# Two linear-attention scans: pair products of 32 keys per column group of TensorE, in place of 128 keys

## The chip, the cores and the metric

One core of a Trainium2 chip. The metric is the device time of one launch in microseconds (us); before the change the median of three runs is 2888.83 us, from 2885.93 to 2891.46.

## What is computed

One inference step of a two-layer recurrent decoder, for 512 prompt tokens of one sequence and 32 sample tokens (8 sequences of 4) that share the weights. Each layer is a half-step feed-forward, a mixer of three branches, and a second half-step feed-forward. The first two branches (HGRN2, 4 heads of 128 channels; GLA, 4 heads of 64 channels) are gated linear scans:

```python
def gated_linear_scan(q, k, v, logf, s0):
    b = jnp.cumsum(gc, axis=2)
    diff = b[:, :, :, None, :] - b[:, :, None, :, :]
    decay = jnp.exp(jnp.where(tri[:, :, None], diff, NEG_BIG))
    att = jnp.einsum('bhtd,bhsd,bhtsd->bhts', qc, kc, decay)
    o = (jnp.einsum('bhts,bhsv->bhtv', att, vc)
         + jnp.einsum('bhtd,bhdv->bhtv', qc * jnp.exp(b), s))
```

The scores `att` of a chunk depend on query, key and a decay per channel, so they are no plain product of two matrices. The third branch (mLSTM) has one decay per head and needs no such levels.

## The kernel before

Activations lie transposed: channels on the 128 partitions, the 544 tokens (512 + 32) along the free dimension. Dense layers run as tiles of 128 output channels: `dense` (L700) does 48 matmuls of 128 x 272 tokens for a tile of 1024 input channels, three products for each piece since the weights and activations are split in two parts (`Wh`, `Wl`, made by GpSimd at L577 and L579 from what a DMA brings).

Between the dense tiles of the mixer TensorE does the *steps* of the scans. The prompt is cut in four chunks of 128 tokens (`NCH`, `CH`). For the first two branches `scan_steps` lists: `v` 0 and 1 (values to token order), `d` 0 and 1 (the diagonal of the scores, two heads each), `lv` 1 to 7 (the levels), then `k`, `u` (states) and `o`, `z` for each head. Level l treats a chunk as blocks of 2^l tokens: the products of the keys of a block's first half with the queries of its second half are the scores at that distance, and before the next level `qkt_update` (L1916) multiplies queries, keys and the running decay so that they are right for blocks of double size. So level l + 1 on TensorE needs all that VectorE does for level l, and VectorE's part needs TensorE's products.

On TensorE a step waits for VectorE and ScalarE to have done the step before (`dve_step`, `act_step`), and VectorE waits for TensorE's step (`pe_step`). What hides these waits is written by hand: `HALVES_BEHIND` gives for each step the number of half dense tiles put behind it, and `weave` puts them there. In branch 0 these numbers are 3, 3, 2, 2, 3 behind levels 1 to 5; one half tile of 1024 channels is 24 matmuls.

What the change touches:

- `d` on TensorE (L887): for each of two heads and four chunks one product of 128 keys by 128 queries into the PSUM tile `SA`, of which only the diagonal is wanted. On VectorE (L1973) one multiplication of all 1024 columns by the identity writes `att`, the zeros beside the diagonal with it. The `d` 0 step ends with four small products for the sample tokens, `sample_products` (L819), as do levels 1 and 2.
- `lv` on TensorE, levels 1 to 5: in branch 0 (L916) 16 products a level, of 128 keys by the 64 queries of the second halves; in branch 1 (L902) 8 products of 128 keys by 128 columns, two heads at once. On VectorE (L2000) four `copy_predicated`, one for each head, of 128 x 256, that put the scores where the level's mask says into `att`.
- Levels 6 and 7 (halves of 32 and 64): only the blocks that are needed, keys of one half by queries of the other (L910 in branch 0, L902 in branch 1); level 6 writes to partitions 0 to 31 and 64 to 95 in turn. VectorE copies them whole (L1996).
- `v` on VectorE (L1960): the low part of the values of the sample tokens.

An fp32 matmul shows in the trace as two passes, each with its weight load: 16 products of a level are 32 rows of PE there.

Of the kernel before, what the change touches and what calls it, by code (L numbers as in the profile page):

```python
# [22 lines left out]
ALU = mybir.AluOpType  # L23
ACT = mybir.ActivationFunctionType

P = 128
# [213 lines left out]
def build(nc, wst, xT, par_d, lb_d, const_d, lvm_d, fg_d, st_h, st_g, st_c, st_n, st_m,  # L240
          yT, p_h, p_g, p_c, p_n, s_h, s_g, s_c, s_n, s_m, x_keep):
    ctx = ExitStack()
    with ctx:
# [60 lines left out]
        att, att_at = sb("att", [P, 4, TOK])  # L304
# [116 lines left out]
        def mask(l):  # L421
            return lvm[:, (l - 1) * P:l * P]
# [7 lines left out]
        def kt(br, h):  # L430

            return h // 2 if br == 1 else h
# [265 lines left out]
        def _(pe):  # L698
# [124 lines left out]
            def state_query(L, br, h, out):  # L823
# [8 lines left out]
                return pe.matmul(out[0:SMP, :], att[0:SMP, h, SEQ:TOK], vts[0:SMP, h, :], start=False, stop=True,  # L832
# [12 lines left out]
            def step(L, s):  # L845
# [8 lines left out]
                Tk, att_ = KTOK[br], att  # L854
# [27 lines left out]
                elif kind == "d":  # L882
                    for i in range(2):
                        hh = 2 * h + i
                        for c in range(NCH):
                            cs = slice(c * CH, (c + 1) * CH)
                            mm = pe.matmul(SA[:, i, cs], K[:, kt(br, hh), cs], Q[:, hh, cs], start=True, stop=True)  # L887
                    if h == 0:
                        mm = sample_products(br)
                elif kind == "lv":  # L890
                    bs, hf = 1 << h, 1 << (h - 1)
                    for hh in range(0, HEADS, 2 if br == 1 else 1):
                        for c in range(NCH):
                            col = (hh % 2) * 256 + c * 64
                            if br == 1:

                                qs = Q[:, hh:hh + 2, c * CH:(c + 1) * CH].rearrange("p h (n b) -> p h n b", b=bs)
                                o = SA[:, hh // 2, :].rearrange("p (h n) -> p h n", h=2)
                                for s0 in range(0, CH, bs) if hf >= 32 else (0,):
                                    e, n = (s0 + hf, 1) if hf >= 32 else (CH, CH // bs)  # L900
                                    o0 = c * 64 + s0 // bs * hf
                                    mm = pe.matmul(o[s0:e, :, o0:o0 + n * hf].rearrange("p h (n b) -> p h n b", b=hf),  # L902
                                                   K[:, kt(br, hh), c * CH + s0:c * CH + e],
                                                   qs[:, :, s0 // bs:s0 // bs + n, hf:bs], start=True, stop=True)
                                continue
                            if hf >= 32:

                                for s0 in range(0, CH, bs):
                                    o0 = col + s0 // bs * hf
                                    mm = pe.matmul(SA[s0:s0 + hf, hh // 2, o0:o0 + hf],  # L910
                                                   K[:, kt(br, hh), c * CH + s0:c * CH + s0 + hf],
                                                   Q[:, hh, c * CH + s0 + hf:c * CH + s0 + bs],
                                                   start=True, stop=True)
                                continue
# [49 lines left out]
                elif kind == "den":  # L964
                    heads = [(hh, slice(hh * SMP, (hh + 1) * SMP)) for hh in range(HEADS)]
                    for hh, g in heads:
                        pe.matmul(SA[g, 0, :], ones[:, 0:SMP], att[:, hh, 0:SEQ], start=True, stop=False,
                                  skip_group_check=True)
# [8 lines left out]
                    for hh, g in heads:  # L977
                        pe.matmul(SA[g, 1, 0:SMP], ones[0:SMP, 0:SMP], att[0:SMP, hh, SEQ:TOK], start=False, stop=True,
                                  skip_group_check=True)
# [5 lines left out]
                elif kind == "o":  # L985
                    for c in range(NCH):
                        cs = slice(c * CH, (c + 1) * CH)
                        pe.matmul(SA[:, 0, cs], V[:, h, cs], att[:, h, cs], start=True, stop=(c == 0))  # L988
# [51 lines left out]
        def _(act):  # L1040
# [263 lines left out]
            def step(L, s):  # L1304
# [30 lines left out]
                elif kind == "a":  # L1335
                    act.wait_ge(d_exp, (L * HEADS + h) + 1)
                    act.activation(att[:, h, 0:SEQ], att[:, h, 0:SEQ], ACT.Exp).then_inc(e_exp, 1)
                    act.activation(att[0:SMP, h, SEQ:TOK], att[0:SMP, h, SEQ:TOK], ACT.Exp).then_inc(e_exp, 1)
# [159 lines left out]
        def _(dve):  # L1498
# [446 lines left out]
            def step(L, s):  # L1945
# [8 lines left out]
                elif kind == "v":  # L1954
                    if (br, h) == (0, 0):
                        ch.did(dve.memset(qm[:, :], 0.0))
                    dve.wait_ge(v_hi, L * 18 + (br * 2 + h) * 3 + 3)
# [13 lines left out]
                elif kind == "d":  # L1971
                    a = att[:, 2 * h:2 * h + 2, 0:SEQ].rearrange("p h (c t) -> p h c t", t=CH)
                    ch.did(TT(a, SA[:, :, :].rearrange("p h (c t) -> p h c t", t=CH),  # L1973
                              ident.unsqueeze(1).unsqueeze(1).to_broadcast([P, 2, NCH, CH]), ALU.mult))
                    if h == 0:
                        ch.did(TT(att[0:SMP, :, SEQ:TOK],
# [9 lines left out]
                elif kind == "lv":  # L1986
                    dve.sem_inc(dve_began, 1)
                    bs, hf = 1 << h, 1 << (h - 1)
                    mk = mask(h).rearrange("p (n b) -> p n b", b=bs)[:, :, hf:bs]
                    for s0 in range(0, CH if hf >= 32 else 1, bs):  # L1990

                        if hf >= 32:
# [341 lines left out]
```

## Time and profile before

| | us |
|---|---|
| runs | 2888.83, 2891.46, 2885.93 |
| the profiled execution | 2893.31 |
| its span, first to last instruction | 2891.5 |
| PE busy / PEld busy | 2853.9 / 2812.0 |
| DVE / ACT / POOL busy | 1668.8 / 951.7 / 1587.0 |

PE is TensorE's matmuls, PEld its weight loads, DVE VectorE, ACT ScalarE, POOL GpSimd. The profiled execution took 4.5 us more than the median of the runs. The mean granted clock of TensorE is 0.995 of full speed. In a timeline a row gives the start and the length in us of a run of equal instructions, the engine, the line, and in x the number of instructions; the rows of matmuls overlap, since a matmul of some 0.2 us latency is followed by the next long before it ends.

### The profile page before, as it was taken

What the parts mean: (1) busy time and instruction counts of PE and PEld (TensorE: products, weight loads), DVE (VectorE), ACT (ScalarE), POOL (GpSimd) and SP (SyncE); (2) the same over time, 40 slices, a digit from 0 to 9 for tenths busy, and PEclk for the clock granted to TensorE, in tenths of its full rate; (3) what the DMA queues carried; (4) which work ended last, traced back from release to release, by engine and by line L of the source; (5) the groups of instructions that cost most, each with busy time, mean ns of one, the idle gap of its engine ahead of it and who ended that gap; (6) DMA issues with size and microseconds to landing.
All of it is one profiled execution on the core that took longest, in us unless ns stands there. A gap on an engine that the chain in (4) does not pass through costs nothing.

```text
span 2891.5 us, 60169 instructions
## 1 busy us (share of the span) xinstructions
PE 2853.9 (99%) x23292; PEld 2812.0 (97%) x23292; DVE 1668.8 (58%) x2419; ACT 951.7 (33%) x1616; POOL 1587.0 (55%) x1466
## 2 busy tenths in 40 slices
PE   8999999999999999999999999999999999999998
PEld 7999999999999999999999999999999999999998
DVE  8664676544453578383784737755454436783745
ACT  4221233032152425251452514320412514442433
POOL 6666776556554674525455253765565546734343
PEclk9999999999999999999999999999999999999999
DMA  5796836565654654353444533364665556443532
GB/s 186 200 254 195 216 103 195 151 157 144 175 167 108 180 166 157 119 174 108 126 146 133 160 109 113 119 186 141 172 162 146 161 137 186 152 154 119 163 119 80
DMA packets 196943, 444.07 MB, mean 154 GB/s; under 512 B 13464, under 2 KB 57664, under 8 KB 195904
## 3 DMA queue, kind: packets, MB, share of 16 engines
q1 hardware_dynamic: 107360, 281.09, 30.0%
q0 software_dynamic: 40128, 125.83, 18.2%
q10 hardware_dynamic: 49248, 34.28, 4.0%
q8 instruction: 142, 2.33, 0.3%
q14 instruction: 65, 0.53, 0.1%
HBM read 422.64 MB, written 144.35 MB: 196 GB/s over the span
## 4 chain that ended last, share of the span: by engine, by line
PE 91%; DVE 3%; ACT 1%; issue 1%; POOL 1%; DMA 1%; DVEq 0%; ACTq 0%; PEld 0%; POOLq 0%; SPq 0%
PE dense L713 59%; PE SA L773 14%; PE SB L773 10%; PE SA L916 1%; PE SA L902 1%; POOL Wl L579 1%; PE SA L988 1%; PE SA L843 1%; DMA pair<-w_sums 1%; PE SA L991 1%; PE SA L887 0%; PE SA L830 0%; POOL Wh L577 0%; PE SB L995 0%; PE SA L957 0%
## 5 line engine op out<-in xcount | busy, mean ns | idle before, releaser
L579 POOL TENSOR_TENSOR Wl<-raw,Wh 128x512 fp32r<-128x512 f32 x620 | 849.9, 1371 | 51.7
L577 POOL TENSOR_SCALAR Wh<-raw 128x512 fp32r<-128x512 f32 x620 | 446.9, 721 | 719.5 <-PEq L718 476.0
L713 PE MATMUL dense<-Hh,Wh 128*128 128x272 f32 x2784 | 587.9, 292 | 12.5 <-POOLq L581 10.5
L713 PE MATMUL dense<-Hh,Wl 128*128 128x272 f32 x2784 | 576.8, 289 | 0.0
L713 PE MATMUL dense<-Hl,Wh 128*128 128x272 f32 x2784 | 575.2, 288 | 0.0
L713 PEld LDWEIGHTS dense<-Hh,Wh 128*128 128x128 f32 x2784 | 437.0, 189 | 22.6 <-issue 15.9
L713 PEld LDWEIGHTS dense<-Hl,Wh 128*128 128x128 f32 x2784 | 438.3, 189 | 0.0
L713 PEld LDWEIGHTS dense<-Hh,Wl 128*128 128x128 f32 x2784 | 435.9, 189 | 0.0
L642 POOL TENSOR_TENSOR Sl<-pair,Sh 128x512 fp32r<-128x512 f32 x120 | 172.5, 1455 | 431.8 <-ACT Sh L1078 430.7
L713 PE MATMUL dense<-Ah,Wh 128*128 128x272 f32 x1408 | 291.8, 288 | 0.8 <-DVE X L1795 0.7
L713 PE MATMUL dense<-Al,Wh 128*128 128x272 f32 x1408 | 290.6, 288 | 0.0
L713 PE MATMUL dense<-Ah,Wl 128*128 128x272 f32 x1408 | 290.4, 287 | 0.0
L713 PEld LDWEIGHTS dense<-Ah,Wh 128*128 128x128 f32 x1408 | 220.7, 188 | 1.6 <-DVE X L1795 0.9
L713 PEld LDWEIGHTS dense<-Al,Wh 128*128 128x128 f32 x1408 | 221.4, 189 | 0.0
L713 PEld LDWEIGHTS dense<-Ah,Wl 128*128 128x128 f32 x1408 | 220.1, 189 | 0.0
L1795 DVE SCALAR_TENSOR_TENSOR X<-dense,X 128x544 f32 x64 | 46.3, 725 | 296.4 <-PE dense L713 295.9
L1078 ACT ACTIVATE Sh<-pair 128x512 fp32r<-128x512 f32 x240 | 144.2, 625 | 41.5 <-PE SA L773 33.2
L1078 ACT ACTIVATE Sh<-wsum 128x512 fp32r<-128x512 f32 x180 | 113.1, 630 | 95.5 <-PE SA L773 48.0
L1570 DVE TENSOR_TENSOR Sl<-wsum,Sh 128x512 fp32r<-128x512 f32 x180 | 136.5, 759 | 0.0
L1570 DVE TENSOR_TENSOR Sl<-pair,Sh 128x512 fp32r<-128x512 f32 x120 | 102.3, 853 | 22.3 <-ACT Sh L1078 22.3
L1098 ACT ACTIVATE tmp<-SA 128x272 f32<-128x272 f32 x60 | 22.9, 381 | 269.1 <-PE SA L773 269.1
L773 PE MATMUL SA<-Mh,Sh 128*128 128x272 f32 x320 | 92.6, 289 | 3.4 <-ACT tmp L1098 3.4
(464 smaller groups left out, 6357.7 us busy)
## 6 DMA issues: line engine op xcount, KB each, us to landing
raw<-wst SPq DMA_DIRECT2D x276, 512.0 KB, 3.6
w_sums<-wst POOLq DMA_DIRECT2D x36, 1536.0 KB, 13.3
w_sums<-wst POOLq DMA_DIRECT2D x18, 2048.0 KB, 16.2
pair<-wst SPq DMA_DIRECT2D x120, 256.0 KB, 3.6
pair<-w_sums SPq DMA_DIRECT2D x60, 512.0 KB, 3.7
wsum<-w_sums SPq DMA_DIRECT2D x60, 512.0 KB, 3.6
w_sums<-w_sums POOLq DMA_DIRECT2D x12, 1536.0 KB, 8.2
wsum<-wst SPq DMA_DIRECT2D x60, 256.0 KB, 2.6
```

The costliest lines, as they stand in the source:

```text
L577: pool.tensor_scalar(Wh[:, j, cs], raw[:, j, cs], 1.0, 0.0, ALU.mult, ALU.add).then_inc(glink, 1)
L579: pool.tensor_tensor(Wl[:, j, cs], raw[:, j, cs], f32(Wh[:, j, cs]), ALU.subtract).then_inc(glink, 1)
L642: pool.tensor_tensor(Sl[:, q, :], slot(q), f32(Sh[:, q, :]), ALU.subtract).then_inc(q_lo_pool, 1)
L713: mm = pe.matmul(dps[slot][:, a, 0:HALF], w[:, ring, w0:w0 + 128], x[:, k, a * HALF:(a + 1) * HALF], start=(k == 0 and n == 0), stop=(k == ...
L773: mm = pe.matmul(out, w[:, q, k * 128:(k + 1) * 128], xs[:, k, :], start=(opens and k == 0 and m == 0), stop=(k == 3 and m == 2), skip_gro ...
L843: return pe.transpose(out, in_, idn)
L902: mm = pe.matmul(o[s0:e, :, o0:o0 + n * hf].rearrange("p h (n b) -> p h n b", b=hf), K[:, kt(br, hh), c * CH + s0:c * CH + e], qs[:, :, s0 ...
L916: mm = pe.matmul(SA[:, hh // 2, col:col + 64], K[:, kt(br, hh), c * CH:(c + 1) * CH], q, start=True, stop=True)
L988: pe.matmul(SA[:, 0, cs], V[:, h, cs], att[:, h, cs], start=True, stop=(c == 0))
L1078: act.activation(Sh[:, q, :], slot(q), ACT.Copy).then_inc(q_hi, 1)
L1570: TT(Sl[:, q, :], slot(q), f32(Sh[:, q, :]), ALU.subtract).then_inc(q_lo, 1)
L1795: STT(xs, dps[j % 2][:, :, 0:HALF], 0.5, xs, ALU.mult, ALU.add).then_inc(slot_free[j % 2], 1)
```

## The change

The scores of levels 1 to 5 and the diagonal lie within blocks of 32 tokens. So the change takes the products for 32 keys at a time: the keys 32 g to 32 g + 31 of a chunk (g from 0 to 3) are the weights, the products go to the partitions 32 g to 32 g + 31 of `SA`, and the moving operand is only the queries of the same 32 tokens (all 32 for `d`; for a level the 16 in second halves, of two heads at once in branch 1). In each step four matmuls of 32 weight columns stand where one of 128 stood. `att` is laid out anew (`attQ` by heads, `attC` by chunks, `attS` for the sample tokens); since the products no longer write zeros beside the 32 x 32 blocks, VectorE sets the 128 x 2048 of `att` to zero in the step `v` 1 of branches 0 and 1. VectorE's multiplication of the diagonal and its predicated copies are cut by the same four groups of 32 partitions, each for all heads and chunks at once. Levels 6 and 7 are written another way and issue the same matmuls. TensorE's order is otherwise as it was.

```diff
                 elif kind == "d":
-                    for i in range(2):
-                        hh = 2 * h + i
-                        for c in range(NCH):
-                            cs = slice(c * CH, (c + 1) * CH)
-                            mm = pe.matmul(SA[:, i, cs], K[:, kt(br, hh), cs], Q[:, hh, cs], start=True, stop=True)
+                    for i in range(2 * NCH):
+                        hh, c = 2 * h + i // NCH, i % NCH
+                        for g in range(0, P, 32):
+                            t = slice(c * CH + g, c * CH + g + 32)
+                            mm = pe.matmul(SA[g:g + 32, 0, 32 * i:32 * i + 32], K[:, kt(br, hh), t], Q[:, hh, t],
+                                           start=True, stop=True)
...
                 elif kind == "lv":
...
-                            q = Q[:, hh, c * CH:(c + 1) * CH].rearrange("p (n b) -> p n b", b=bs)[:, :, hf:bs]
-                            mm = pe.matmul(SA[:, hh // 2, col:col + 64], K[:, kt(br, hh), c * CH:(c + 1) * CH],
-                                           q, start=True, stop=True)
+                    n = 2 if br == 1 else 1
+                    for hh in range(0, HEADS, n):
+                        for c in range(NCH if hf < 32 else 0):
+                            for g in range(4):
+                                s0 = c * CH + 32 * g
+                                q = Q[:, hh:hh + n, s0:s0 + 32].rearrange("p h (n b) -> p h n b", b=bs)[:, :, :, hf:bs]
+                                mm = pe.matmul(o[32 * g:32 * g + 32, hh:hh + n, c, :].rearrange(
+                                    "p h (n b) -> p h n b", b=hf), K[:, kt(br, hh), s0:s0 + 32], q, start=True, stop=True)
...
                 elif kind == "v":
...
+                    if br < 2 and h == 1:
+                        ch.did(dve.memset(att[:, 0:4 * SEQ], 0.0))
                     dve.wait_ge(v_hi, L * 18 + (br * 2 + h) * 3 + 3)
...
                 elif kind == "d":
-                    a = att[:, 2 * h:2 * h + 2, 0:SEQ].rearrange("p h (c t) -> p h c t", t=CH)
-                    ch.did(TT(a, SA[:, :, :].rearrange("p h (c t) -> p h c t", t=CH),
-                              ident.unsqueeze(1).unsqueeze(1).to_broadcast([P, 2, NCH, CH]), ALU.mult))
+                    for j in range(0, P, 32):
+                        g = slice(j, j + 32)
+                        ch.did(TT(attC[g, 2 * NCH * h:2 * NCH * (h + 1), g],
+                                  SA[g, 0, 0:2 * NCH * 32].rearrange("p (c t) -> p c t", t=32),
+                                  ident[g, g].unsqueeze(1).to_broadcast([32, 2 * NCH, 32]), ALU.mult))
...
                 elif kind == "lv":
...
-                    for i in range(HEADS if hf < 32 else 0):
-                        a = att[:, i, 0:SEQ].rearrange("p (c n b) -> p c n b", c=NCH, b=bs)
-                        src = SA[:, i // 2, (i % 2) * 256:(i % 2) * 256 + 256]
-                        ch.did(dve.copy_predicated(a[:, :, :, hf:bs],
-                                                   mk.unsqueeze(1).to_broadcast([P, NCH, CH // bs, hf]),
-                                                   src.rearrange("p (c n b) -> p c n b", c=NCH, b=hf)))
+                    for j in range(4 if hf < 32 else 0):
+                        g = slice(32 * j, 32 * j + 32)
+                        ch.did(dve.copy_predicated(
+                            attC[g, :, g].rearrange("p c (n b) -> p c n b", b=bs)[:, :, :, hf:bs],
+                            mask(h)[g, g].rearrange("p (n b) -> p n b", b=bs)[:, :, hf:bs].unsqueeze(1).to_broadcast(
+                                [32, HEADS * NCH, 32 // bs, hf]),
+                            SA[g, 0, 0:HEADS * NCH * 16].rearrange("p (c n b) -> p c n b", c=HEADS * NCH, b=hf)))
```

The order of VectorE's instructions in branch 0 from the dense tile behind step `v` 0 on (L1835: the tile's gate multiplied; `vst`: values of the sample tokens; `lvm`: the masks), before:

```order
338 L1835 TENSOR_TENSOR setA<-dense,tmp 128x544
339 L1960 TENSOR_TENSOR vst<-SB,vst 32x256 x2
340 L1963 COPY colG<-SA 128x16
341 L1964 COPY colW<-SA 128x16
342 L1965 COPY colS<-SA 128x4
343 L1967 TENSOR_SCALAR const<-SA,const 128x4 x2
```

and with the change:

```order
338 L1830 TENSOR_TENSOR setA<-dense,tmp 128x544
339 L1953 MEMSET att 128x2048
340 L1957 TENSOR_TENSOR vst<-SB,vst 32x256 x2
341 L1960 COPY colG<-SA 128x16
342 L1961 COPY colW<-SA 128x16
343 L1962 COPY colS<-SA 128x4
344 L1964 TENSOR_SCALAR const<-SA,const 128x4 x2
```

The memset stands ahead of the value step's subtractions, behind the gate of the tile; all else keeps its place.

TensorE at level 1 of branch 0 (`setA` the queries, `kbuf` the keys), before:

```order
1581 L713 MATMUL dense<-Hh,Wl 128x272 x2
1582 L916 MATMUL SA<-setA,kbuf 128x64 x16
1583 L819 MATMUL SB<-setA,kbuf 32x32 x4
1584 L713 MATMUL dense<-Hh,Wh 128x272 x2
1585 L713 MATMUL dense<-Hl,Wh 128x272 x2
```

and with the change:

```order
1543 L716 MATMUL dense<-Hh,Wl 128x272 x2
1544 L903 MATMUL SA<-setA,kbuf 32x16 x64
1545 L822 MATMUL SB<-setA,kbuf 32x32 x4
1546 L716 MATMUL dense<-Hh,Wh 128x272 x2
1547 L716 MATMUL dense<-Hl,Wh 128x272 x2
```

The step holds 64 matmuls where it held 16, at the same place between the same dense tiles.

## Rows read from the trace of the kernel before

**Rows 1.** Page, part 1: busy us (share of the span) and instructions of the engines.

```profile
PE 2853.9 (99%) x23292; PEld 2812.0 (97%) x23292; DVE 1668.8 (58%) x2419; ACT 951.7 (33%) x1616; POOL 1587.0 (55%) x1466
```

**Rows 2.** Page, part 5: GpSimd's first half of splitting weights; last, its idle time.

```profile
L577 POOL TENSOR_SCALAR Wh<-raw 128x512 fp32r<-128x512 f32 x620 | 446.9, 721 | 719.5 <-PEq L718 476.0
```

**Rows 3.** Timeline of PE, branch 0, layer 0: steps d 1, level 1, level 3.

```profile
513.27 1.95 PE L887 MATMUL SA<-setA,kbuf 128*128 128x128 f32 x16
...
514.97 0.50 PE L713 MATMUL dense<-Hh,Wh 128*128 128x272 f32 x2
...
524.08 3.68 PE L916 MATMUL SA<-setA,kbuf 128*128 128x64 f32 x32
...
528.05 0.39 PE L713 MATMUL dense<-Hh,Wh 128*128 128x272 f32 x1
...
550.28 3.68 PE L916 MATMUL SA<-setA,kbuf 128*128 128x64 f32 x32
...
553.77 0.50 PE L713 MATMUL dense<-Hh,Wh 128*128 128x272 f32 x2
```

**Rows 4.** Timeline of PE: level 6 of branch 0; two products of the mLSTM's den step.

```profile
581.91 0.41 PE L713 MATMUL dense<-Hh,Wl 128*128 128x272 f32 x2
582.25 1.21 PE L910 MATMUL SA<-setA,kbuf 128*32 128x32 f32 x64
583.38 0.52 PE L713 MATMUL dense<-Hh,Wh 128*128 128x272 f32 x2
...
931.00 0.84 PE L972 MATMUL SA<-setA,nPb 128*32 128x128 f32 x24
931.65 0.24 PE L975 MATMUL SA<-qnS,ones 128*32 128x32 f32 x8
```

**Rows 5.** Lines L910, L972, L975: ns of one pass (min/median/max), first and last start us.

```profile
L910 PE MATMUL SA<-setA,kbuf x192: 196/196/270, 582.2 to 2014.4; 128*32 128x32 f32 x128, 128*64 128x64 f32 x64
...
L972 PE MATMUL SA<-setA,nPb x48: 272/273/273, 931.0 to 2354.4; 128*32 128x128 f32 x48
...
L975 PE MATMUL SA<-qnS,ones x16: 192/194/196, 931.7 to 2354.6; 128*32 128x32 f32 x16
```

**Rows 6.** Timeline of DVE and PE, branch 0: levels 3, 4 and 6, what follows each.

```profile
554.13 1.43 DVE L2000 COPY_PREDICATED att<-lvm,SA 128x256 f32<-128x256 uint8 x4 [6.22 <-PE SA L916]
555.47 1.22 DVE L1930 TENSOR_TENSOR setA<-setA 128x1024 f32<-128x1024 f32 x1
...
558.95 0.73 DVE L1937 TENSOR_TENSOR setA<-setA 128x256 f32<-128x256 f32 x1
...
559.91 3.76 PE L916 MATMUL SA<-setA,kbuf 128*128 128x64 f32 x32
...
568.65 0.39 DVE L1937 TENSOR_TENSOR setA<-setA 128x128 f32<-128x128 f32 x1
...
569.57 3.68 PE L916 MATMUL SA<-setA,kbuf 128*128 128x64 f32 x32
...
583.64 1.40 DVE L1996 COPY att<-SA 32x512 f32<-32x512 f32 x2 [2.91 <-PE SA L910]
585.07 1.23 DVE L1930 TENSOR_TENSOR setA<-setA 128x1024 f32<-128x1024 f32 x1
```

**Rows 7.** Timeline of DVE and PE, branch 0: step v 1, then step cols.

```profile
501.23 0.72 DVE L1835 TENSOR_TENSOR setA<-dense,tmp 128x544 f32<-128x544 f32 x1 [2.12 <-ACT tmp L1233]
502.38 0.86 DVE L1960 TENSOR_TENSOR vst<-SB,vst 32x256 fp32r<-32x256 f32 x2 [0.42 <-ACT vts L1332]
...
503.60 0.40 PE L843 MATMUL SA<-const,rows 4*128 4x4 f32 x5
```

**Rows 8.** Groups of instructions by line, DVE: a memset (busy us, mean ns, idle).

```profile
L1873 DVE MEMSET setB<- 64x1088 f32 x4 | 3.9, 965 | 1.4 <-DVE setB L1867 0.8 <-issue 0.6
```

**Rows 9.** Windows of 5 us around mLSTM's step un: busy us of engines, PEclk, DMA.

```profile
910.00:915.00 5.00, 5.00 (x38) 5.00 (x37) 0.00 (x0) 0.62 (x1) 0.13 (x1) 0.80 0.99 190
915.00:920.00 5.00, 5.00 (x24) 5.00 (x25) 0.86 (x4) 0.00 (x0) 3.08 (x4) 0.50 1.13 209
```

More of the change, by code:

```diff
@@ L303, in build @@
         kbuf, kbuf_at = sb("kbuf", [P, 4, TOK])
-        att, att_at = sb("att", [P, 4, TOK])
+        att, att_at = sb("att", [P, 4 * TOK])
+        attQ = att[:, 0:4 * SEQ].rearrange("p (h t) -> p h t", h=4)
+        attC = att[:, 0:4 * SEQ].rearrange("p (c t) -> p c t", t=CH)
+        attS = att[0:SMP, 4 * SEQ:4 * TOK].rearrange("p (h t) -> p h t", h=4)
         gates, gates_at = sb("gates", [P, KT, TOK])
@@ L831, in state_query @@
                               start=(b < 4), stop=(b > 4), skip_group_check=True)
-                return pe.matmul(out[0:SMP, :], att[0:SMP, h, SEQ:TOK], vts[0:SMP, h, :], start=False, stop=True,
+                return pe.matmul(out[0:SMP, :], attS[:, h, :], vts[0:SMP, h, :], start=False, stop=True,
                                  skip_group_check=True)
@@ L853, in step @@
                 Q, K, V = R0[br], KB[br], R2[br]
-                Tk, att_ = KTOK[br], att
+                Tk = KTOK[br]
                 if kind == "rows":
@@ L891, in step @@
                     bs, hf = 1 << h, 1 << (h - 1)
[L892 to L914, printed above, removed]
-                            q = Q[:, hh, c * CH:(c + 1) * CH].rearrange("p (n b) -> p n b", b=bs)[:, :, hf:bs]
-                            mm = pe.matmul(SA[:, hh // 2, col:col + 64], K[:, kt(br, hh), c * CH:(c + 1) * CH],
-                                           q, start=True, stop=True)
@@ new lines, in step @@
+                    o = SA[:, 0, 0:HEADS * NCH * 16].rearrange("p (h c b) -> p h c b", h=HEADS, c=NCH)
+                    n = 2 if br == 1 else 1
[6 more added lines that the diff above has]
+                                    "p h (n b) -> p h n b", b=hf), K[:, kt(br, hh), s0:s0 + 32], q, start=True, stop=True)
+                        for c in range(NCH if hf >= 32 else 0):
+                            for s0 in range(0, CH, bs):
+                                o0 = c * 64 + s0 // bs * hf
+                                mm = pe.matmul(SA[s0:s0 + hf, hh // 2, :].rearrange("p (h n) -> p h n", h=2)[
+                                                   :, hh % 2:hh % 2 + n, o0:o0 + hf],
+                                               K[:, kt(br, hh), c * CH + s0:c * CH + s0 + hf],
+                                               Q[:, hh:hh + n, c * CH + s0 + hf:c * CH + s0 + bs],
+                                               start=True, stop=True)
@@ L966, in step @@
                     for hh, g in heads:
-                        pe.matmul(SA[g, 0, :], ones[:, 0:SMP], att[:, hh, 0:SEQ], start=True, stop=False,
+                        pe.matmul(SA[g, 0, :], ones[:, 0:SMP], attQ[:, hh, :], start=True, stop=False,
                                   skip_group_check=True)
@@ L977, in step @@
                     for hh, g in heads:
-                        pe.matmul(SA[g, 1, 0:SMP], ones[0:SMP, 0:SMP], att[0:SMP, hh, SEQ:TOK], start=False, stop=True,
+                        pe.matmul(SA[g, 1, 0:SMP], ones[0:SMP, 0:SMP], attS[:, hh, :], start=False, stop=True,
                                   skip_group_check=True)
@@ L987, in step @@
                         cs = slice(c * CH, (c + 1) * CH)
-                        pe.matmul(SA[:, 0, cs], V[:, h, cs], att[:, h, cs], start=True, stop=(c == 0))
+                        pe.matmul(SA[:, 0, cs], V[:, h, cs], attQ[:, h, cs], start=True, stop=(c == 0))
                         if c:
@@ L2027, in step @@
                     dve.wait_ge(e_exp, (L * HEADS + h) * 2 + 2)
-                    ch.did(TT(att[:, h, 0:SEQ], att[:, h, 0:SEQ], SA[:, 1, :], ALU.mult))
-                    ch.did(TT(att[0:SMP, h, SEQ:TOK], att[0:SMP, h, SEQ:TOK], SB[0:SMP, 0, 32:64], ALU.mult))
+                    ch.did(TT(attQ[:, h, :], attQ[:, h, :], SA[:, 1, :], ALU.mult))
+                    ch.did(TT(attS[:, h, :], attS[:, h, :], SB[0:SMP, 0, 32:64], ALU.mult))
                 elif kind == "k":
```

24 lines of the change are left out of this document (11 added, 13 removed).

## The prediction

> **What bounds the kernel now.** I read the page first, then the timeline around the steps that change. TensorE is busy for 2853.9 us, 99% of the span [rows 1]. GpSimd, which prepares its weights, stood idle for 719.5 us ahead of its first split instruction, 476.0 of them waiting for TensorE to give up a weight buffer [rows 2]: it is ahead, not behind. So what is taken off TensorE's stream comes off the time, as long as VectorE still has its part of a step done when TensorE comes to the next one. Both have to be priced: TensorE's matmuls, and the wait at the next step.
>
> **What a step costs now.** A step's price is the time from its first matmul to the next dense one. Step `d` 1: 514.97 - 513.27 = 1.70 us. Level 3 of branch 0: 553.77 - 550.28 = 3.49 us. Level 1 of branch 0, with the sample products behind it: 528.05 - 524.08 = 3.97 us, so these four products add 0.48 us [rows 3]. A level of branch 1 has the same 16 passes of 128 keys by 128 columns as a `d` step, and I take 1.70 us for it. In two layers there are 10 levels of branch 0, 10 levels of branch 1 and 8 `d` steps, and 12 of these 28 carry sample products: 10 x 3.49 + 18 x 1.70 + 12 x 0.48 = 71.3 us.
>
> **What it costs after.** The 128-key level takes 3.49 us / 32 = 0.109 us for each pass [rows 3] although its moving operand has half the columns of the `d` step's, which takes about the same: 128 weight columns set that pace. The new passes have 32 weight columns and at most 32 moving ones, and there are four times as many: 128 in a level of branch 0, 64 in a level of branch 1 or a `d` step, in all 10 x 128 + 18 x 64 = 2432. How fast do they follow each other? The nearest row is level 6 of branch 0: 64 passes of 32 by 32, whose outputs go to two groups of 32 partitions in turn, with 1.21 us from the first start to the last end [rows 4]. One pass lasts 0.196 us [rows 5], so the pace is (1.21 - 0.196) / 63 = 16 ns for two groups, or 32 ns for one group's turn. In the den step four groups take turns: 24 passes of 128 columns in 0.84 us, and 8 passes of 32 columns in 0.24 us [rows 4], where one alone lasts 0.194 [rows 5]: they start (0.24 - 0.194) / 7 = 6.6 ns apart, which I call 6. If four groups overlap in the same way as two, 32 / 4 = **8 ns** a pass. I take this, since the new steps use four groups and the same 32 columns. The bounds are that 6 ns and 16 ns (level 6, the longest such row there is: 64 passes, so one that no short burst explains). To each step comes an edge: level 6 takes 583.38 - (581.91 + 0.25) = 1.22 us between the dense passes around it, 0.25 us being the turn of the last two dense ones, and 64 x 16 ns is 1.02, so 0.20 us. After: 10 x (128 x 0.008 + 0.20) = 12.2 us, 18 x (64 x 0.008 + 0.20) = 12.8 us, and the sample products, 8 passes of one group at 32 ns in 12 steps, 3.1 us. Sum 28.1 us, so TensorE saves **43.2 us**; at 16 ns it would be 22.5 + 22.0 + 3.1 = 47.6 us and a saving of 23.7.
>
> The Trainium skill, "TensorE: Matmul & The Clock Gate", section "Part 1: The HAM clock gate", says that starts of matmuls are never less than about 25 ns apart, however few columns they have. Level 6 shows 16 ns and den's eight less, with passes of different column groups, so I let the rows decide; what such a pace would make of this kernel is the third case below.
>
> **VectorE's part.** Elements per partition of the predicated copies stay the same, four copies of 256, so the work itself costs nothing more. But each copy now begins at another group of 32 partitions. Where VectorE's next instruction begins at the same partition, it starts before the last one ends: the four copies of level 3 end at 554.13 + 1.43 = 555.56, and the next begins at 555.47, 0.09 us earlier. The two copies of level 6, at partitions 0 and 64, end at 585.04, and the next one begins 0.03 us later [rows 6]. I take the difference, 0.12 to 0.13 us, for each of the four changes of group in a level: 0.5 us. The bounds are nothing (the predicated copy may not behave like the plain one) and twice that.
>
> The Trainium skill, "VectorE: DVE Perf Modes", section "Two Vector instructions with no wait between them", has the rule for this: an instruction whose operands start in another quadrant of partitions than those before it is held until they have ended, whatever its kind. By it the 0.5 us is due at predicated copies too; without it the sum would be better by the 1.4 us of the next paragraph.
>
> Who waits for this? TensorE's level 4 starts at 559.91, 0.23 us after VectorE's last instruction of level 3 (558.95 + 0.73): nothing to spare, so 0.5 us more is a stall of 0.5. Level 5 starts at 569.57, 0.53 us after level 4's end at 569.04: 0.3 to spare, a stall of 0.2 [rows 6]. Behind levels 1, 2 and 5 stand three half tiles where levels 3 and 4 have two, and a half tile is 24 dense matmuls: they cover 0.5 us, and if that cover were gone too, each would cost as much again. That the steps of TensorE become shorter takes nothing from this cover, since VectorE's part begins when TensorE's step ends. Two layers: **1.4 us**. The diagonal in four pieces is hidden by the half tile behind `d` 0 and the three behind `d` 1; two pieces of 256 columns took 0.86 us in the value step [rows 7], so four take 1.7, and if the cover were gone, it would be some tenths at each of 8 steps.
>
> **The memset.** A memset of 1088 columns took 0.965 us [rows 8], so 2048 take 1.82. In branch 0 it queues behind the gate of the tile (501.23 + 0.72 = 501.95) and ahead of the value subtractions, which now end at 502.38 + 0.86 = 503.24. TensorE's step `cols` follows at 503.60 [rows 7], so nothing hides a delay there. After: 501.95 + 1.82 + 0.86 = 504.63, **1.4 us** later in each layer, 2.8 in all. In branch 1 it falls mostly under VectorE's wait for ScalarE's split of the values, which the value step has in branch 0 too (0.42 us) [rows 7]; I take 0.2 us for both layers, between nothing and 2.8.
>
> **Sum.** 43.2 - 1.4 - 2.8 - 0.2 = 38.8 us less. Against the profiled execution's own 2893.3 that is 2854.5; the median of the runs is 4.5 us below that execution, so **2850 us**, 1.3% faster. A measurement of this kernel can tell 0.2%, some 6 us, from no change.
>
> **The rivals.**
> - *Two groups at a time, or instructions that don't come fast enough*: 16 ns a pass. For it: 64 passes are the longest row seen, and a level of branch 0 now has 128, each with a weight load, in about a microsecond; a short run like den's may live on what was queued ahead. Against it: level 6 has nothing left over at its two groups, each of which starts a pass when the last has had its 32 ns, so the row shows no limit of the stream. Time: -23.7 + 4.4 = -19.3, so 2870 us.
> - *A floor of about 25 ns between starts*: the 24 passes of den with four groups have (0.84 - 0.273) / 23 = 24.7 ns [rows 4, 5], with 128 columns. At 24.7 ns: 33.6 + 32.0 + 3.1 = 68.7 us, 2.6 saved and 4.4 of stalls, so 2891 us. Against it: 4 x 25 ns is the turn of 128 columns, as at the 0.109 us above, so columns explain it without a floor.
> - *Slower: one group at a time*. If both passes of an fp32 product, which write the same group, hold back the next group's, each pass has its turn of 32 ns: 10 x 4.30 + 18 x 2.25 + 3.1 = 86.6 us, 15.3 more than now, with the stalls 19.7: 2909 us. It decides from about 24 ns a pass on. Against it are the 16 ns of level 6, whose two groups are fp32 products with two passes each.
> - *Slower: the clock falls.* In mLSTM's step `un`, which has products of few moving columns, the granted clock goes to 0.80 and then 0.50 of full speed in two windows of 5 us [rows 9], 2.4 to 1.2 GHz, which loses 1.0 + 2.5 = 3.5 us at least. The new steps have few columns too. Were it to fall at each of the 20 levels, 70 us would be lost, and the time 2920; it turns the sum from 12 falls on. Against it: level 6 is such a step and the dense row behind it lasts 0.52 us for two passes as that behind level 3 lasts 0.50 [rows 3, 4], and the new steps last about a microsecond.
>
> That the change doesn't do what it says is excluded: the order shows 64 matmuls of 32 columns at a level, and four times 32 partitions on VectorE.
>
> **How the numbers follow.** The forecast, 2850, has 0.62; its own bounds are 2841 (6 ns, so 9.7 + 10.5 + 3.1 = 23.3 us instead of 28.1, and no stalls) to 2859 (stalls three times as long). 16 ns: 0.21. 25 ns: 0.07. One group at a time 0.06, the clock 0.04. The range takes in the first two cases with the second's stalls: 2841 to 2876. Faster 0.83 (the first two), same 0.07 (the third), slower 0.10 (the last two).
>
> **What would show it.** In the profile after: a level 3 of branch 0 with 128 passes in about 1.2 us up to the next dense matmul, a `d` 1 of 64 in about 0.7; PE's wait for VectorE ahead of `cols` up by 1.4 us a layer; 0.03 us gaps in place of overlaps between the predicated copies, and short waits of PE ahead of levels 4 and 5 in branch 0; a PEclk of 1.0 through the scans. The prediction is wrong if a level of branch 0 still takes over 2 us, if dense tiles behind a step run at half pace, or if PE's waits grow by more than 10 us.

## The result, and the profile after

| | before | the change |
|---|---|---|
| median of the runs, us | 2891.09 (7 runs) | 2875.44 (7 runs, 2869.89 to 2880.02) |
| the profiled execution / its span, us | 2893.31 / 2891.5 | 2874.27 / 2872.5 |
| mean granted clock | 0.995 | 0.993 |

The change makes the kernel faster: ratio 0.9949, 95% interval 0.9937 to 0.996, 15.6 us. The forecast was 38.8 us less. The sign was right and the time lies just inside the range, but only 40% of the gain came.

The page of the changed kernel, part 1 (busy us, share, instructions) and, of part 3, the queue that carries instructions (packets, MB, share); they answer to [rows 1]:

```profile
PE 2816.8 (98%) x25116; PEld 2770.6 (96%) x25116; DVE 1701.2 (59%) x2447; ACT 951.7 (33%) x1616; POOL 1598.6 (56%) x1466
...
q8 instruction: 157, 2.57, 0.4%
```

The same queue on the page of the kernel before:

```profile
q8 instruction: 142, 2.33, 0.3%
```

TensorE has 1824 passes more, and its busy time fell by 37 us. The span fell by 19.0 only, so TensorE stood idle for 18 us more; and its busy time holds dense matmuls at half pace, as shown below.

The timeline of PE in branch 0, layer 0: steps `d` 1, level 1 and level 3, each with the dense row behind it (start us, length us, line, passes). They answer to [rows 3]:

```profile
514.93 0.76 PE L890 MATMUL SA<-setA,kbuf 128*32 128x32 f32 x64
515.63 0.52 PE L716 MATMUL dense<-Hh,Wh 128*128 128x272 f32 x2
...
524.85 1.34 PE L903 MATMUL SA<-setA,kbuf 128*32 128x16 f32 x128
526.01 0.42 PE L822 MATMUL SB<-setA,kbuf 128*32 128x32 f32 x8
526.36 0.52 PE L716 MATMUL dense<-Hh,Wh 128*128 128x272 f32 x2
...
547.56 1.27 PE L903 MATMUL SA<-setA,kbuf 128*32 128x16 f32 x128
548.76 0.52 PE L716 MATMUL dense<-Hh,Wh 128*128 128x272 f32 x2
```

Level 3 takes 548.76 - 547.56 = 1.20 us where it took 3.49, and `d` 1 takes 0.70 for 1.70. A pass has (1.27 - 0.185) / 127 = 8.5 ns (0.185 us is the mean of one pass on that line). So the new steps cost what was forecast.

What took the gain back shows in the waits of PE (engine, tile, line <- what it waited for: us in all, times, longest us):

```profile
PE dense L716 <- issue: 8.0, 3, 3.6
PE SA L846 <- DVEq L2106: 6.0, 6, 1.8
...
PE SA L903 <- DVEq L2106: 2.1, 4, 1.0
PE SA L903 <- issue: 2.0, 1, 2.0
PE SA L890 <- issue: 1.5, 1, 1.5
...
PE SA L890 <- DVEq L2106: 0.7, 2, 0.3
```

and, in the kernel before, the row that answers to the second:

```profile
PE SA L843 <- DVEq L2109: 2.5, 4, 1.1
```

The kernel before has none of the "issue" rows here, waits in which nothing that the profile shows held TensorE: 8.0 + 2.0 + 1.5 = 11.5 us in five gaps. The second row has the steps `v` and `cols`, which share a line: the four waits of before, 2.5 us, are all at `v`; with the change two more come to it, of 1.75 and 1.76 us, at `cols`. Here is the longest gap, behind level 4, PE's timeline (in brackets the idle time and its releaser):

```profile
555.54 1.26 PE L903 MATMUL SA<-setA,kbuf 128*32 128x16 f32 x128 [0.50 <-DVEq L2106]
...
557.60 0.41 PE L716 MATMUL dense<-Hh,Wh 128*128 128x272 f32 x2
561.63 0.61 PE L716 MATMUL dense<-Hl,Wh 128*128 128x272 f32 x2 [3.62 <-issue]
562.04 0.66 PE L716 MATMUL dense<-Hh,Wl 128*128 128x272 f32 x2
...
567.65 0.41 PE L716 MATMUL dense<-Hh,Wh 128*128 128x272 f32 x2
```

Eight dense passes after the level, TensorE stops for 3.6 us in the middle of a dense tile. Then two passes last 0.66 us instead of 0.41: the clock is at half. The windows of the changed kernel (length, busy us of PE, PEld, DVE, ACT, POOL, then PEclk, DMA, GB/s), the first behind `cols`, the second behind this gap:

```profile
505.00:510.00 5.00, 4.98 (x42) 4.85 (x43) 1.40 (x7) 0.00 (x0) 0.00 (x0) 0.66 0.28 101
...
561.00:567.00 6.00, 5.37 (x24) 5.37 (x24) 2.00 (x2) 0.00 (x0) 2.35 (x2) 0.50 0.59 210
```

and of the kernel before:

```profile
505.00:510.00 5.00, 5.00 (x47) 4.88 (x47) 2.03 (x8) 0.62 (x1) 0.50 (x1) 1.00 0.35 113
...
561.00:567.00 6.00, 6.00 (x52) 6.00 (x52) 3.60 (x7) 0.00 (x0) 4.22 (x4) 1.00 0.33 90
```

In these two places the granted clock falls to its lower level, 1.2 of 2.4 GHz, right after TensorE stood idle.

**The balance of the two profiled executions.** I took each stretch of TensorE's stream apart: for a step, the time from the last dense pass ahead of it to the first behind it, and for the half tiles between, first to last start; the order of the steps is the same in both kernels.

| term | forecast, us | measured, us |
|---|---|---|
| the 28 steps without waits | 71.3 to 28.1: -43.2 | 72.2 to 29.5: -42.7 |
| TensorE waits for VectorE at levels | +1.4 | +2.7 |
| it waits for the memset (`cols`; `d` 0 in branch 1) | +3.0 | +4.4 |
| half clock behind `cols`, both layers | 0 | +2.8 |
| "issue" gaps, with the half clock behind two of them | 0 | +16.6 |
| all other stretches | 0 | -2.8 |
| sum | -38.8 | -19.0 |

The 16.6 are 1.4 behind level 2, 6.3 behind level 4 and 1.7 in `d` 1 of branch 1 in layer 0; 2.2 in level 2 and 5.0 behind level 4 of branch 1 in layer 1. In the last term the mLSTM's step `un`, where the clock falls too [rows 9], cost 4.9 us less than before with the dense tiles behind it. In the experiments' profiles that figure lies between 4.9 us less and nothing, with the same code in all, so I take it for chance; it may be why the profiled pair differs by 19.0 us and the medians by 15.6. The same term holds 1.5 us lost to half clock at 1857.5 us, behind a step (L866) that the change does not touch and during which TensorE hardly idled (4.94 us busy of the 5 from 1853 on): idle time is not all that brings the clock down.

The wait at `cols` comes from these rows of DVE, which answer to [rows 7]: the gate, the memset, the value step's subtractions.

```profile
500.91 0.72 DVE L1830 TENSOR_TENSOR setA<-dense,tmp 128x544 f32<-128x544 f32 x1 [2.12 <-ACT tmp L1228]
502.01 1.76 DVE L1953 MEMSET att<- 128x2048 f32 x1 [0.38 <-issue]
503.80 0.86 DVE L1957 TENSOR_TENSOR vst<-SB,vst 32x256 fp32r<-32x256 f32 x2
```

### The profile page after: what moved, and what is told of

Same layout as the page of the kernel before. It is cut to its first block, busy times and chain, and to the rows that moved or that the text cites. A ratio compares the mean times of both kernels' runs of the same rounds, so it can differ in the third digit from the quotient of the medians.

```text
span 2872.5 us, 63845 instructions
## 1 busy us (share of the span) xinstructions
PE 2816.8 (98%) x25116; PEld 2770.6 (96%) x25116; DVE 1701.2 (59%) x2447; ACT 951.7 (33%) x1616; POOL 1598.6 (56%) x1466
## 4 chain that ended last, share of the span: by engine, by line
PE 90%; DVE 4%; issue 2%; ACT 2%; POOL 1%; DMA 1%; DVEq 0%; ACTq 0%; PEld 0%; POOLq 0%; SPq 0%
PE dense L716 59%; PE SA L776 14%; PE SB L776 10%; POOL Wl L582 1%; PE SA L983 1%; PE SA L903 1%; PE SA L846 1%; PE SA L986 1%; PE SA L833 0%; PE SA L908 0%; DMA pair<-w_sums 0%; POOL Wh L580 0%; PE SB L990 0%; DVE tmp L2157 0%; DMA X<-xT 0%
## 5 line engine op out<-in xcount | busy, mean ns | idle before, releaser
L580 POOL TENSOR_SCALAR Wh<-raw 128x512 fp32r<-128x512 f32 x620 | 453.0, 731 | 689.7 <-PEq L721 454.2
L716 PE MATMUL dense<-Hh,Wh 128*128 128x272 f32 x2784 | 591.3, 294 | 11.5 <-POOLq L584 10.1
L716 PEld LDWEIGHTS dense<-Hh,Wh 128*128 128x128 f32 x2784 | 439.9, 190 | 22.0 <-issue 15.6
```

The source lines that it names most:

```text
L580: pool.tensor_scalar(Wh[:, j, cs], raw[:, j, cs], 1.0, 0.0, ALU.mult, ALU.add).then_inc(glink, 1)
L716: mm = pe.matmul(dps[slot][:, a, 0:HALF], w[:, ring, w0:w0 + 128], x[:, k, a * HALF:(a + 1) * HALF], start=(k == 0 and n == 0), stop=(k == ...
```

## The experiments

**Theory A**: TensorE's instructions arrive in pages of 256 (blocks of instructions, not the profile's page), and it idles when it has gone through one before the next is there. An fp32 product is four instructions (two passes, each a weight load and a matmul), so the 64 products of a level of branch 0 are 256, a whole page in 1.1 us. Before, they were 64. Two facts of the trace led to it. The packets on the queue q8 (kind: instruction) are 16,384 bytes each, and there are 157 of them where there were 142; 1824 passes are 3648 instructions, or 14.25 pages. And each of the five gaps ends 1.2 to 1.5 us after such a packet has landed. The memset and the half clock behind it are the second part of the theory. Rivals: the gaps belong to their place (a weight transfer, a write conflict); they are a late consequence of the memset; the memset's delay can't be had for less.

I also counted all of TensorE's records in the trace (matmuls, weight loads, semaphore, register and branch instructions) up to each gap, and took the rest of a division by 256. The rest is the same within a layer if gaps are at page edges; it differs between the layers since the feed-forwards between them are loops, whose instructions count each time they run. The table has every gap over 0.6 us in the scans for which the profile names no releaser, counted from the last start ahead of it to the next start (0.2 to 0.3 us more than the idle time in the rows above); its rows are filled by the experiments below.

| run | gap in us, at time: rest | |
|---|---|---|
| the change | 1.47 at 537.5, 3.90 at 557.7, 1.72 at 694.4: 79, 79, 79 | 2.17 at 1951.6, 3.52 at 2147.6: 225, 225 |
| memset in `d` 0 | 0.94 at 537.0, 3.96 at 556.7: 79, 79 | 1.89 at 1949.5: 225 |
| stream shifted | 0.90 at 531.6, 0.91 at 538.7, 1.24 at 550.9: 79, 79, 79 | 3.10 at 1940.0, 4.10 at 1982.0: 225, 225 |
| zero once a layer | 1.38 at 534.1, 1.46 at 544.6, 3.53 at 556.0, 1.28 at 690.9: 79 each | 1.90 at 1948.5: 225 |
| 64 keys (the five runs below) | none | none |
| 32 keys at levels 1 and 2 | 1.09 at 534.9, 0.80 at 546.3: 79, 79 | 0.88 at 1930.4: 225 |

**The memset in step `d` 0**, ahead of VectorE's wait for TensorE:

```diff
+                if kind == "d" and h == 0:
+                    ch.did(dve.memset(att[:, 0:4 * SEQ], 0.0))
                 dve.wait_ge(pe_step, ONE + no + 1)
...
                 elif kind == "v":
...
-                    if br < 2 and h == 1:
-                        ch.did(dve.memset(att[:, 0:4 * SEQ], 0.0))
```

> The memset of the scores stands in step d 0, ahead of VectorE's wait for TensorE's products, instead of in step v 1. Theory A (the memset, and the half clock that follows TensorE's idling for it, are one part of what came back; the other part is TensorE running out of instructions, which this edit leaves as it is): in both layers the step cols takes 1.5 us again instead of 3.34 and 3.25, the dense half tile behind it 2.98 instead of 4.29 and 4.51 at a granted clock of 1.0, and the wait of 0.42 ahead of d 0 in branch 1 is gone: 6.5 + 0.8 = 7.3 us less than the changed kernel, some 2868, with the idle gaps of 1.4 to 3.9 us near levels 2 and 4 at the same places in the instruction stream. Theory B (the delay only moves, since VectorE is late for d 1 now): no gain, 2875, and a new wait of 1 us or more ahead of d 1. Theory C (the gaps near levels 2 and 4 are a late consequence of the memset): they go too, and the time falls by over 15 us, under 2861.

Measured: 2870.73 us (2868.92 to 2877.79), ratio to before 0.9937 (0.9923 to 0.9951); that is not clear of the change's own runs. `cols` has its old price and the full clock behind it, and theory C falls, since the gaps near levels 2 and 4 stayed. But theory B was half right too. PE's timeline at `d` 1 of this run, and then DVE's ahead of it:

```profile
512.24 0.41 PE L716 MATMUL dense<-Hh,Wl 128*128 128x272 f32 x2
514.49 0.75 PE L890 MATMUL SA<-setA,kbuf 128*32 128x32 f32 x64 [1.83 <-DVEq L2106]
```

```profile
509.23 0.72 DVE L1830 TENSOR_TENSOR setA<-dense,tmp 128x544 f32<-128x544 f32 x1 [2.43 <-ACT tmp L1228]
510.33 1.76 DVE L1946 MEMSET att<- 128x2048 f32 x1 [0.38 <-issue]
```

The memset came not in VectorE's idle time but behind the gate of a dense tile that VectorE has to do first (its queue waited 2.43 us for that gate), and so the wait moved to `d` 1. By the balance the move itself is worth 1.0 us: the waits ahead of `d` 1 cost 6.3 us where those at `cols` and `d` 0 had cost 4.4, and the 2.8 us of half clock are gained. The rest of the difference between the two profiles lies elsewhere: the gaps cost 8.1 us here for 16.6, and the 4.9 us at `un` are not gained.

**The stream shifted by 112 instructions**: 28 products of `d` 0 are done twice.

```diff
-                    for i in range(2 * NCH):
+                    for i in [*range(2 * NCH)] + ([*range(7)] if (L, br, h) == (0, 0, 0) else []):
```

> In layer 0 the step d 0 of branch 0 does 28 of its products twice: 112 more instructions of TensorE and 56 passes, 0.45 us by 8 ns a pass. All else is the changed kernel. Theory A (TensorE's instructions come in pages of 256, and it idles at the end of a page that it went through in less than about 4 to 6 us): every page edge moves by 112 instructions, so the gaps leave level 2 and the half tile behind level 4 of layer 0, and level 2 of layer 1. By the durations that the pages would have, the shortest are 1.4 us, ending in level 3 of layer 0, 1.1 us, ending in level 1 of layer 1, and 1.9 us, ending behind or in level 5 of layer 1; there the gaps are now, 1.5 to 4 us each. The gaps of one layer still lie a multiple of 256 instructions apart. The time may go either way by some 8 us around 2876. Theory D (the gaps belong to their place: a weight transfer, a VectorE step or a write conflict at levels 2 and 4): they stay in the same steps, and the time is 2876.

Measured: 2876.77 us (2869.60 to 2878.19), the same as the change. But the gaps moved. PE's timeline of layer 1, levels 1 and 5:

```profile
1939.95 0.20 PE L903 MATMUL SA<-setA,kbuf 128*32 128x16 f32 x2
1939.98 0.20 PE L822 MATMUL SB<-setA,kbuf 128*32 128x32 f32 x1
1943.08 0.35 PE L822 MATMUL SB<-setA,kbuf 128*32 128x32 f32 x6 [2.91 <-issue]
...
1980.98 1.21 PE L903 MATMUL SA<-setA,kbuf 128*32 128x16 f32 x123 [0.30 <-DVEq L2106]
1986.11 0.30 PE L903 MATMUL SA<-setA,kbuf 128*32 128x16 f32 x5 [3.92 <-issue]
```

These are the two steps that were named before the run, and the gaps at level 2 of layer 1 and behind level 4 of its branch 1 are gone. In layer 0 there are three, all small: behind level 1, in level 2, and this one, two dense passes behind level 3:

```profile
549.50 1.27 PE L903 MATMUL SA<-setA,kbuf 128*32 128x16 f32 x128
550.70 0.52 PE L716 MATMUL dense<-Hh,Wh 128*128 128x272 f32 x2
552.16 0.41 PE L716 MATMUL dense<-Hl,Wh 128*128 128x272 f32 x2 [0.95 <-issue]
```

Here the shortest page of layer 0 ends, 1.4 us long, as it was worked out before the run; but 1.24 us of gap behind it are few against the 4.1 behind a page of 2.1 us, and a page of 6.2 us has 0.91 behind it. Which edge becomes a gap, and how long, is not given by the page's duration alone. But that TensorE stops at a page edge and nowhere else is the plain reading: five gaps, at other instructions than before, all at the same rests, although 112 is no multiple of 256. Theory D is out.

**64 keys in branch 0**: half the instructions for the same scores.

```diff
+                    kw = 32 if br == 1 else 64
...
-                            for g in range(4):
-                                s0 = c * CH + 32 * g
+                            for g in range(P // kw):
+                                s0 = c * CH + kw * g
```

> Levels 1 to 5 of branch 0 by 64 keys in two column groups: 32 products a level instead of 64, so 128 instructions instead of 256; the diagonal and branch 1 keep 32 keys. Level 7 has 32 passes of 64 by 64 in (2.10 - 0.20) = 1.90 us, 59 ns each for one column group, so 30 ns for two in turn: a level takes 64 x 0.030 + 0.2 = 2.1 us instead of 1.29, 8 us more in ten levels. Theory A (instructions in pages): the gaps of 1.36, 6.3 and 2.2 us in branch 0 and behind it go, 9.9 us with the half clock; those in branch 1 may move. Sum about 2874, between 2868 and 2880. Theory D (the gaps belong to their place, not to the number of instructions): they stay, 2883. VectorE's copies have as many elements as before and cost the same.

Measured: 2865.78 us (2864.55 to 2868.90), ratio 0.9914 (0.99 to 0.9927). Level 3 of this run in PE's timeline:

```profile
548.72 2.06 PE L904 MATMUL SA<-setA,kbuf 128*64 128x32 f32 x64
550.71 0.52 PE L716 MATMUL dense<-Hh,Wh 128*128 128x272 f32 x2
```

By the balance's measure a level takes 2.08 us, as forecast (1.28 in the change), and no row of PE's waits says "issue" any more. It is 8 us better than the sum. By the two profiles most of that are the two gaps in branch 1 (1.7 and 5.0 us; the second stood in the profile of the change alone), which I had left in. So slower products with half the instructions make the faster kernel.

**Both edits:**

> Both edits at once: 64 keys in branch 0, and the memset in step d 0. Theory A: the two parts add: 2874 - 7 = 2867, between 2860 and 2873; no wait over 0.2 us ahead of cols beyond that of the kernel before, no gap of over 1 us in branch 0, all granted clocks through branch 0 at 1.0. If it is over 2873, one of the two does not do what theory A says of it.

Measured: 2864.89 us (2861.27 to 2866.16), ratio 0.9909 (0.9895 to 0.9922); in the sum's range for this run, but hardly below the kernel without the second edit: the waits ahead of `d` 1 (1.9 and 1.25 us in each layer) cost 6.3 us, nearly as much as the waits at `cols` and `d` 0 and the half clock did (7.4 us).

**The scores set to zero once a layer**, in step `v` 0 of branch 0. What a branch writes above the diagonal the next writes again; below it the zeros last.

```diff
                     if (br, h) == (0, 0):
                         ch.did(dve.memset(qm[:, :], 0.0))
-                    if br < 2 and h == 1:
                         ch.did(dve.memset(att[:, 0:4 * SEQ], 0.0))
```

> The changed kernel with 32 keys everywhere, but the scores are set to zero once a layer, in step v 0 of branch 0, where VectorE had nothing to do for 5 us (from 493.3 to 498.7 in the run with the memset in d 0). Branch 1 needs no second one: what branch 0 writes above the diagonal is written again, and what lies below stays zero. Theory A: no wait of TensorE in its place, neither ahead of cols (3.34 us back to 1.5, and full clock behind it) nor ahead of d 1 (2.12 us in that run, back to 0.215) nor ahead of d 0 in branch 1: 6.5 + 0.8 = 7.3 us less than the changed kernel's 2875.4, so 2868, with the idle gaps at page edges as they were. If the memset was not what made the waits at cols, they stay, and the time is 2875.

> Both: 64 keys in branch 0 and the scores set to zero once a layer in step v 0. Against the run with 64 keys and the memset in d 0 (2864.9), the waits ahead of d 1 go, 1.9 us in branch 0 and 1.25 in branch 1 of each layer: 6.3 us, so 2858.6, between 2854 and 2863. No idle gap of TensorE over 1 us from the second step cols to the end of branch 1 is expected, and the waits at levels 4 and 5 of branch 0 (0.6 and 0.25 us) stay.

Measured: 2867.58 us (2863.95 to 2868.29), ratio 0.9915 (0.9901 to 0.9928), with 32 keys; 2856.33 us (2855.60 to 2858.09), ratio 0.9881 (0.9865 to 0.9896), with 64. Both are where they were expected. The timeline of DVE with 64 keys, step `v` 0:

```profile
493.01 1.76 DVE L1953 MEMSET att<- 128x2048 f32 x1 [0.38 <-issue]
498.02 0.86 DVE L1957 TENSOR_TENSOR vst<-SB,vst 32x256 fp32r<-32x256 f32 x2 [3.25 <-ACT vts L1328]
```

The memset takes 1.76 us (1.82 were forecast) and has 3.25 us to spare behind it. So its 7 us in the change were a matter of its place, but for the 0.8 us at `d` 0 of branch 1, where there is no memset any more.

**Two copies of 64 partitions, and a half tile moved:**

```diff
-                    for j in range(4 if hf < 32 else 0):
-                        g = slice(32 * j, 32 * j + 32)
+                    kw = 32 if br == 1 else 64
+                    for j in range(0, P if hf < 32 else 0, kw):
+                        g = slice(j, j + kw)
```

> As the kernel with 64 keys and one memset a layer, but VectorE takes the scores of a level of branch 0 with two predicated copies of 64 partitions by 512 columns, not four of 32 by 256. The columns that are passed over add up to the same 1024. Theory (each change of the partition where an instruction starts costs 0.13 us, a gap of 0.03 instead of an overlap of 0.10): two changes less, 0.26 us, and two fixed parts less, so VectorE's part of a level ends 0.3 us earlier; the wait ahead of level 4 falls from 0.6 to 0.3 us and that ahead of level 5 from 0.25 to nothing: 1.1 us in all, 2857.5 if the kernel without it gives 2858.6. If the price is by columns alone, nothing changes.

> As the kernel with two copies, but one half dense tile is moved in branch 0 from behind step d 1 (where VectorE is done 4 us before TensorE comes to level 1) to behind level 3. Expected: the wait ahead of level 4 goes, 0.3 us in each layer, no new wait ahead of level 1: 0.6 us less, about 2857; nothing that a measurement can tell by itself, but the wait must leave the trace. A rival: the half tile's own VectorE and GpSimd work comes at a worse time, and a wait of the same size appears at level 5 or 1.

Measured: 2854.75 us (2854.66 to 2857.67), ratio 0.9876 (0.9861 to 0.9891), the lowest median of all, but not clear of the other kernels with 64 keys and one memset a layer. DVE's copies at level 3 of the change, and then of this run:

```profile
549.02 1.85 DVE L1995 COPY_PREDICATED att<-lvm,SA 32x256 f32<-32x256 uint8 x4 [4.56 <-PE SA L903]
550.90 1.23 DVE L1925 TENSOR_TENSOR setA<-setA 128x1024 f32<-128x1024 f32 x1
```

```profile
547.78 1.46 DVE L1996 COPY_PREDICATED att<-lvm,SA 64x512 f32<-64x512 uint8 x2 [4.34 <-PE SA L904]
549.27 1.23 DVE L1926 TENSOR_TENSOR setA<-setA 128x1024 f32<-128x1024 f32 x1
```

From the first copy to the update behind it: 1.34 us before the change [rows 6], 1.88 with it, 1.49 with two copies. The change's 0.54 are the 0.5 forecast; two copies less, and with them two changes of partition, bring 0.39 back (the run does not tell a copy's own fixed price from the change of partition). The wait ahead of level 4 fell from 0.6 to 0.26 us and that ahead of level 5 is gone, as expected. With one half tile moved behind level 3 the wait ahead of level 4 left the trace, but the time is 2857.16 us (2854.46 to 2859.01), not below: 0.3 us a layer is under what these runs can tell.

**32 keys at levels 1 and 2 again**, where three half tiles follow:

```diff
-                    kw = 32 if br == 1 else 64
+                    kw = 32 if br == 1 or h <= 2 else 64
```

> The fastest kernel so far (64 keys at levels 1 to 5 of branch 0, two copies, one memset a layer, 2854.8), but with 32 keys and four copies at levels 1 and 2 of branch 0, which have three half dense tiles behind them. Without gaps these levels take 1.51 us instead of 2.45 each: 3.8 us less in two layers, 2851, and the longer part of VectorE (0.3 us) stays under its cover. By pages: a level with its sample products has 272 instructions, with 144 of the half tiles between, so a page that ends in or just behind a level can last as little as 1.3 us; TensorE then idles for 1.4 to 4 us, as it did there in every run with 32 keys (0.9 to 3.1 us at levels 1 and 2). Theory A expects one or two such gaps in four levels, which takes back 2 to 6 us: 2855, between 2851 and 2859, and the gaps at page edges and nowhere else.

Measured: 2856.41 us (2855.07 to 2859.09), ratio 0.9886 (0.9869 to 0.9902). A level without a gap takes 1.51 us, and three gaps of 0.8 to 1.1 us are there, at page edges: behind level 2 and in level 3 of layer 0, in level 1 of layer 1. By the profile they take back 2.7 of the 3.8 us that the steps give; the medians (2854.75 without these steps) can't tell what is left. PE's waits of this run:

```profile
PE SA L904 <- issue: 1.3, 2, 0.7
...
PE dense L716 <- issue: 0.8, 1, 0.8
```

## Why the prediction was wrong, step by step

- **What bounds the kernel, and the steps' price: right.** 8 ns a pass with four groups in turn, read from level 6 and den [rows 4, 5], holds at 8.5: 42.7 us for 43.2. No pace of 16 ns, no single group. By the Trainium skill's floor of 25 ns ("TensorE: Matmul & The Clock Gate", section "Part 1: The HAM clock gate") level 3 would have taken some 3.4 us, an estimate (128 x 25 ns and the edge of 0.20); it took 1.20, at 8.5 ns a pass, so the floor does not hold for passes of different column groups.
- **The step that failed: that the pace of a step is all that its instructions can cost.** The rival of "instructions that don't come fast enough" was there, but as an even pace of 16 ns, and what was set against it, that level 6 with its 64 passes "shows no limit of the stream", is no argument about a longer stream: 64 passes are 128 instructions, half a page, and 128 are a page. The passes came at 8.5 ns until the page ended, and then TensorE stood for 1.5 to 3.9 us (0.8 to 4.1 over all the runs). In the change the pages that ended in a gap had lasted 1.8, 2.1, 4.0, 4.4 and 9.1 us (here the next packet started only 10.3 us after the page did); of the pages under 6 us in the first two branches, four passed without one (3.6, 5.0, 5.0 and 5.4). Before the change a page in the first two branches lasted some 14 us (packets at 503.5, 514.1, 531.1, 546.2 and 561.1). The cost, 16.6 us of the 19.8 by which the profiled pair missed the forecast, was in no term. It could have been seen: the queue's packets and their 16 KB stand in the trace of before, and the order gives the instructions. That the time lies inside the range is luck: the range reached that far for a pace of 16 ns, which did not come.
- **The memset at `cols`, and the half clock.** I priced the memset's wait at 1.4 us, with the memset right behind the gate's end. It was 1.8, since the memset began 0.38 us after that end, a pause that the sum put at nothing. Behind that wait the dense tile lost another 1.3 and 1.5 us at half clock. The clock rival asked if the few columns of the new steps bring the clock down, and they don't: it stays at 1.0 through steps of 128 passes. But it fell behind idle time, and so two of the "issue" gaps were lengthened in the same way.
- **VectorE's holds: right in place and size.** The copies stand 0.03 us apart instead of overlapping, level 4 of layer 0 waited 0.56 us for 0.5 (part of that is the updates behind the copies, 0.2 us longer than before). In layer 1 it was 1.06: the three updates behind the copies took 4.96 us there, against 4.46 in layer 0 and 4.26 before the change, with GpSimd's splits running beside them at other moments. That those overlaps are the cause was only seen, not tried.
- **The memset in branch 1**: 0.4 us a layer at `d` 0, not 0.1.
- What was named as proof of an error came: dense tiles at half pace behind a step, and waits of PE up by over 10 us.

The Trainium skill, "Runtime: NRT & Kernel Launch", section "Instruction fetch mechanics", says that instructions come in blocks of 256, the next one fetched while the current one runs, and that the cost of crossing an edge is mostly hidden. The size agrees with every rest in the table; "hidden" holds before the change, and not with it: 21 gaps of 0.8 to 4.1 us in five runs.

## What to carry to other kernels

Many small matmuls may be cheap for the array and dear for the instruction stream: count the instructions of a burst (here four for an fp32 product) and ask how long a page of 256 then lasts; in the changed kernel four of the six pages under 5 us ended in a gap, and half the instructions at over three times the time a pass (29 ns for 8.5) was the better bargain. Price an idle TensorE at more than its idle time, since the clock may be at half behind it. And a long instruction that needs nothing belongs where its engine's queue is idle, which is not always where its result is wanted: VectorE's memset cost 7 us in step `v` 1 and nothing in step `v` 0.

## What was not expected of the hardware

The gaps end 1.2 to 1.6 us after the instruction packet has landed, in all 21. When the packet for the next page starts is not settled: taken one to one, it starts from 2.0 us ahead of the first instruction of the page that is being gone through to 5.9 us behind it in the first two branches of the changed kernel, once 10.3. So a short page need not end in a gap. All six gaps of over 3 us were followed by half clock, which cost another 1.4 to 2.7 us each. So were all six waits of 2.0 us at `cols`, which have another wait of 1.0 to 1.4 us five microseconds ahead of them; the four of 2.1 us at `d` 1 were not, nor the gaps of up to 2.2 us in level 2. What decides between those was not tried.
